# Feature order k*128+p for the input projections of a two-layer fp32 trunk, conditioning sums by transposes, gate and value units in two transfers

## The diff under test

Feature k*128+p instead of p*8+k lies on partition p for all input projections, the router, the norm scales and `c`. So `xn` is read in blocks of 128 adjacent elements, and `c` and the four norm scales are loaded in pieces of 4 bytes; the scales move behind the fourth unit of the stream and get a semaphore apart from `c`. The sums of the conditioning become four 128x128 transposes of `acc` (in place of 8 matmuls) and a VectorE sum over 128 elements. A gate and value unit (A or B) is loaded by two transfers of 512 KB, one for the gate columns and one for the value columns, and the counts of the semaphores follow.

```diff
             def columns(w, b, half):
 
-                return w.rearrange("(p k) n -> p k n", p=P)[:, 4 * half:4 * half + 4, 512 * b:512 * b + 512]
+                return w.rearrange("(k p) n -> p k n", p=P)[:, 4 * half:4 * half + 4, 512 * b:512 * b + 512]
...
                 half = int(kind == "B")
-                src = gate_up.rearrange("(p k) (g n) -> p (k g) n", p=P, g=2)
-                sp.dma_start(dst[:].rearrange("p (k n) -> p k n", k=8),
-                             src[:, 8 * half:8 * half + 8, 256 * s:256 * s + 256]).then_inc(full, 16)
-
-
-            for k in range(4):
-                g = t[("mix_norm_g", "ffn_norm_g")[k % 2]][k // 2]
-                sp.dma_start(vecs[:, 8 * k:8 * k + 8], g.rearrange("(p k) -> p k", p=P)).then_inc(s_vec, 16)
-            sp.dma_start(vecs[:, 32:40], t["c"].rearrange("a (p k) -> p (a k)", p=P)).then_inc(s_vec, 16)
+                src = gate_up.rearrange("(k p) n -> p k n", p=P)[:, 4 * half:4 * half + 4, :]
+                for g in range(2):
+                    sp.dma_start(dst[:].rearrange("p (k g n) -> p k g n", k=4, g=2)[:, :, g, :],
+                                 src[:, :, FFN * g + 256 * s:FFN * g + 256 * s + 256]).then_inc(full, 16)
+
+
+            sp.dma_start(vecs[:, 32:40], t["c"].rearrange("a (k p) -> p (a k)", p=P),
+                         allow_slow_non_contiguous=True).then_inc(s_c, 16)
...
+                if n == 3:
+                    for k in range(4):
+                        g = t[("mix_norm_g", "ffn_norm_g")[k % 2]][k // 2]
+                        sp.dma_start(vecs[:, 8 * k:8 * k + 8], g.rearrange("(k p) -> p k", p=P),
+                                     allow_slow_non_contiguous=True).then_inc(s_vec, 16)
...
                 if part in (2, 5):
                     dst, src = (gate1 if part == 2 else gate2)[:, 512 * half:512 * half + 512], bank[ADA_BANK][:]
+                    V.tensor_copy(dst, src).then_inc(mod_ready, 1)
                 else:
                     i = {0: 0, 1: 1, 3: 2, 4: 3}[part]
-                    rows = slice(64 * half, 64 * half + 64)
-                    dst, src = mods[rows, layer, i, :], bank[ADA_BANK][rows, 0:KT]
-                V.tensor_copy(dst, src).then_inc(mod_ready, 1)
+                    V.reduce_sum(mods[:, layer, i, 4 * half:4 * half + 4],
+                                 bank[ADA_BANK][:].rearrange("p (k n) -> p k n", k=4), AX.X).then_inc(mod_ready, 1)
...
             def tile_of(a, c, kt):
 
-                return a[:, c, :].rearrange("p (q k) -> p k q", k=KT)[:, kt, :]
+                return a[:, c, P * kt:P * kt + P]
...
                 else:
-                    rows = slice(64 * (k % 2), 64 * (k % 2) + 64)
-                    cols = a.rearrange("p (q k) -> p k q", k=KT)
-                    for kt in range(KT):
-                        last = mm(bank[ADA_BANK][rows, kt:kt + 1], cols[:, kt, :], ones[:, 0:1], start=True, stop=True)
+                    for q in range(4):
+                        last = tr(bank[ADA_BANK][:, P * q:P * q + P], a[:, P * q:P * q + P], ident)
                     last.then_inc(acc_summed, 1)
```

More of the change, by code:

```diff
@@ L98, with stream_loads @@
 SLOT_ORDER = [(N_DENSE + i) % DENSE_RING for i in range(DENSE_RING)] + [9, 10]
+LOADS = {"A": 2, "B": 2, "D": 1, "G": 2}
+MOE_KINDS = [kind for _, kind, _ in FFN_ORDER]
+def stream_loads(n):
+    if n >= N_DENSE:
+        return LOADS[MOE_KINDS[n - N_DENSE]]
+    unit = STREAM[n]
+    if unit[0] == "W" and W_FFN <= unit[1] < W_RET_IN:
+        return LOADS[FFN_ORDER[unit[1] - W_FFN][1]]
+    return 1
 SPATIAL_BANKS = [(5, 6), (5, 6), (0, 1), (5, 6)]
@@ L220, in trunk @@
             sem(n) for n in ("acc0_zero", "acc0_used", "acc_summed", "mod_ready", "row_summed"))
-        s_cst, s_x, s_vec, s_ws, s_pos, s_invf, s_decay, s_wr, s_fing, s_out = (
-            sem(n) for n in ("s_cst", "s_x", "s_vec", "s_ws", "s_pos", "s_invf", "s_decay", "s_wr", "s_fing", "s_out"))
+        s_cst, s_x, s_c, s_vec, s_ws, s_pos, s_invf, s_decay, s_wr, s_fing, s_out = (
+            sem(n) for n in ("s_cst", "s_x", "s_c", "s_vec", "s_ws", "s_pos", "s_invf", "s_decay", "s_wr", "s_fing", "s_out"))
         ln_full = [sem(f"ln_full{i}") for i in range(2)]
@@ L326, in _ @@
                                  allow_slow_non_contiguous=True).then_inc(s_pos, 16)
-                    sp.dma_start(wr[:], t["moe_w_router"][0].rearrange("(p k) n -> p k n", p=P)).then_inc(s_wr, 16)
+                    sp.dma_start(wr[:], t["moe_w_router"][0].rearrange("(k p) n -> p k n", p=P)).then_inc(s_wr, 16)
                     sp.dma_start(brow[:], t["moe_b_router"][0:1, :].to_broadcast([P, NE])).then_inc(s_wr, 16)
@@ L370, in raw_times @@
         def raw_times(n):
-            return 16 * (n // DENSE_RING + 1)
+            return 16 * sum(stream_loads(m) for m in range(n % DENSE_RING, n + 1, DENSE_RING))
         def moe_raw_times(k, u, experts):
-            before = sum(1 for n in range(N_DENSE) if n % DENSE_RING == k) if k < DENSE_RING else 0
-            return experts * (16 * FU // MOE_RING) + 16 * (before + u // MOE_RING + 1)
+            before = sum(stream_loads(n) for n in range(N_DENSE) if n % DENSE_RING == k) if k < DENSE_RING else 0
+            mine = [LOADS[kind] for kind in MOE_KINDS][u % MOE_RING::MOE_RING]
+            return experts * (16 * sum(mine)) + 16 * (before + sum(mine[:u // MOE_RING + 1]))
         @block.scalar
@@ L446, in down_hi @@
                                      copy).then_inc(at_hi, 1)
-            act.wait_ge(s_vec, 80)
+            act.wait_ge(s_c, 16)
             nc.scalar.activation(sc[:], vecs[:, 32:40], ACT.Silu).then_inc(sc_ready, 1)
@@ L806, in norm_scale @@
                 dve.wait_ge(mod_ready, 12 * layer + (4 if not second else 10))
-                dve.wait_ge(s_vec, 80)
+                dve.wait_ge(s_vec, 64)
                 link(V.tensor_scalar(mulv[:], mods[:, layer, 2 * second + 1, :], 1.0, None, ALU.add))
```

## The computation

```python
sc = jax.nn.silu(c)
for i in range(DEPTH):
    mod = sc @ ada_w[i] + ada_b[i]                       # 1024 -> 6 * 1024
    sh1, s1, g1, sh2, s2, g2 = [m[:, None, :] for m in jnp.split(mod, 6, axis=-1)]
    h = rmsnorm(x, mix_norm_g[i]) * (1.0 + s1) + sh1
    y = chunked_sgu(h, ...) if i % 2 == 0 else retention(h, ...)
    x = x + g1 * y
    h = rmsnorm(x, ffn_norm_g[i]) * (1.0 + s2) + sh2
    y = swiglu(h, w_gate_up, w_down) if i % 2 == 0 else moe_swiglu(h, ...)
    x = x + g2 * y
return rmsnorm(x, final_norm_g)

def moe_swiglu(h, w_router, b_router, w_gate_up, w_down):
    logits = (t @ w_router).astype(jnp.float32) + b_router.astype(jnp.float32)
    top_v, top_i = lax.top_k(logits, TOP_K)
    ...
    for e in range(N_EXPERTS):
        y = y + gates[:, e:e + 1] * swiglu(t, w_gate_up[e], w_down[e])
```

## Baseline

| | us |
|---|---|
| median of 3 runs | 1567.15 |
| lowest and highest run | 1565.61, 1570.23 |
| span of the profiled execution, first to last instruction | 1570.6 |
| TensorE busy (matmuls), share of the span | 1466.1 (93%) |
| VectorE busy | 1257.6 (80%) |
| ScalarE busy | 834.1 (53%) |
| share of TensorE in the chain that ended last | 84% |
| share of VectorE in it | 9% |

### Profiler output for the unedited kernel

How to read it: one execution, slowest core, us unless ns; L and a number is a source line. 1 busy time by engine, 2 the same in 40 slices (tenths; PEclk the granted TensorE clock), 3 DMA queues, 4 the chain that set the end, 5 groups by cost and what they waited for, 6 DMA issues and landing times.

```text
span 1570.6 us, 18760 instructions
## 1 busy us (share of the span) xinstructions
PE 1466.1 (93%) x6487; PEld 1202.7 (77%) x6487; DVE 1257.6 (80%) x1483; ACT 834.1 (53%) x752; POOL 97.3 (6%) x46
## 2 busy tenths in 40 slices
PE   4899978999979999978999999999999999999994
PEld 2787756888857777767888888888888888888883
DVE  5999666666779945876989989899898998998986
ACT  1442333333333325434767667677675776776753
POOL 0035020000023122000000000000000000000000
PEclk9899988999989999988999999999999999999997
DMA  9988646666536764754999989999999899999941
GB/s 333 358 299 268 200 146 214 221 231 218 205 118 223 265 216 165 268 175 148 358 313 350 368 297 350 318 342 372 297 353 362 302 357 310 345 368 300 352 158 42
DMA packets 287764, 427.37 MB, mean 272 GB/s; under 512 B 7984, under 2 KB 211768, under 8 KB 287712
## 3 DMA queue, kind: packets, MB, share of 16 engines
q1 hardware_dynamic: 286896, 424.03, 79.2%
q0 software_dynamic: 816, 2.69, 0.7%
HBM read 425.64 MB, written 1.05 MB: 272 GB/s over the span
## 4 chain that ended last, share of the span: by engine, by line
PE 84%; DVE 9%; issue 3%; ACT 3%; DMA 1%; SPq 0%; DVEq 0%; ACTq 0%
PE bank L1247 17%; PE bank L1249 17%; PE bank L1248 17%; PE bank L1265 7%; PE bank L1267 7%; PE bank L1266 7%; PE bank L1532 4%; DVE acc L759 2%; PE bank L1327 2%; PE bank L1426 1%; DVE x_sb L857 1%; ACT hi L403 1%; DVE lo L736 1%; DVE val_t L819 1%; DMA x_sb<-in_x 1%
## 5 line engine op out<-in xcount | busy, mean ns | idle before, releaser
L1125 DVE TENSOR_TENSOR lo<-raw,hi 128x2048 fp32r<-128x2048 f32 x261 | 594.8, 2291 | 85.4 <-ACT hi L403 78.1
L403 ACT ACTIVATE hi<-raw 128x2048 fp32r<-128x2048 f32 x261 | 500.5, 1921 | 169.4 <-PE bank L1249 137.8
L1247 PE MATMUL bank<-hi,h_hi 128*128 128x512 f32 x1200 | 485.4, 405 | 33.1 <-DVE h_lo L827 14.8
L1248 PE MATMUL bank<-lo,h_hi 128*128 128x512 f32 x1200 | 478.0, 398 | 0.0
L1249 PE MATMUL bank<-hi,h_lo 128*128 128x512 f32 x1200 | 477.8, 398 | 0.0
L1247 PEld LDWEIGHTS bank<-hi,h_hi 128*128 128x128 f32 x1200 | 232.3, 194 | 86.0 <-DVE h_lo L827 15.3
L397 ACT ACTIVATE hi<-raw 128x2048 fp32r<-128x2048 f32 x92 | 175.8, 1915 | 186.8 <-PE bank L1249 115.3
L1248 PEld LDWEIGHTS bank<-lo,h_hi 128*128 128x128 f32 x1200 | 232.6, 194 | 49.4 <-issue 1.7
L1249 PEld LDWEIGHTS bank<-hi,h_lo 128*128 128x128 f32 x1200 | 231.6, 193 | 49.9
L1265 PE MATMUL bank<-hi,a_hi 128*128 128x512 f32 x568 | 233.4, 411 | 5.1 <-DVE a_lo L953 3.1
L1267 PE MATMUL bank<-hi,a_lo 128*128 128x512 f32 x568 | 224.3, 395 | 0.0
(11 more groups left out here) (174 smaller groups left out, 821.0 us busy)
## 6 DMA issues: line engine op xcount, KB each, us to landing
raw<-in_moe_w_gate_up SPq DMA_DIRECT2D x176, 1024.0 KB, 6.8
raw<-in_moe_w_down SPq DMA_DIRECT2D x88, 1024.0 KB, 6.7
raw<-in_ada_w SPq DMA_DIRECT2D x48, 1024.0 KB, 5.2
raw<-in_ret_w_in SPq DMA_DIRECT2D x24, 1024.0 KB, 6.7
raw<-in_ffn_w_gate_up SPq DMA_DIRECT2D x22, 1024.0 KB, 5.4
raw<-in_sgu_w_in SPq DMA_DIRECT2D x16, 1024.0 KB, 12.7
raw<-in_ffn_w_down SPq DMA_DIRECT2D x11, 1024.0 KB, 4.9
raw<-in_sgu_w_out SPq DMA_DIRECT2D x8, 1024.0 KB, 4.9
```

The lines of the kernel that those rows point to most:

```text
L403: nc.scalar.activation(hi[w % SPLIT_RING][:], raw[k][:], copy).then_inc(split_hi, 1)
L1125: V.tensor_tensor(lo[w % SPLIT_RING][:], raw[k][:], hi[w % SPLIT_RING][:].bitcast(f32), ALU.subtract).then_inc(units_dve, 1)
L1247: mm(bank[b][:], ah, wh[:, cols], start=kt == 0, stop=False)
L1248: mm(bank[b][:], ah, wl[:, cols], start=False, stop=False)
```

## A guess before measuring

The prediction took TensorE, 99.6% busy in the expert stage, half of the run, as the limit. Its terms -26 - 4 - 15 + 3 + 5 gave -37 us, 1530 us, between 1508 and 1552 in 8 cases of 10.

## On the chip

Change in run time: -3.8%.

| | us |
|---|---|
| before, median of 4 runs | 1567.65 |
| after, median of 4 runs | 1508.19 (1507.06 to 1510.44) |
| ratio, 95% interval | 0.9623 [0.9609, 0.9637] |
| span of the profiled execution, before / after | 1570.6 / 1508.7 |
| TensorE busy | 1466.1 / 1396.2 |

What follows compares the result with a forecast made beforehand.

Steps and rivals of the forecast that it cites:

- the largest term: Expert stage: the gather's matmuls, 69.2 us busy with strided xn, would take 43 us with adjacent operands, about 26 us off.
- the loss at the start: Kernel start: 5,120 pieces of 4 bytes go through full queues; estimated 5 us lost, not measured by any row.
- The pitch: Gather in the expert stage: 150 ns per matmul with adjacent operands, in place of 240 ns.
- The separate 4 us for the transposes of `xn`: Transposes of xn: 64 strided at 195 ns each against 128 ns for adjacent ones; 4 us off.
- The conditioning sums: Conditioning: 256 small matmuls, 33.2 us, become 64 transposes, 8 us; 25 us leave TensorE, 15 counted.
- 3 us back for the new VectorE sum: Conditioning on VectorE: 16 sums of 128x512 take at most 11 us, of which 3 us counted on the path.
- the discount for VectorE: Conditioning stages: VectorE also sets the pace, so only 15 of the 25 us leaving TensorE were counted.
- The way to slower: Expert stage: DMA falling from 339 to some 315 GB/s would lengthen 770 us by 7%, about 1590 us; slower overall 0.05.

## Looking back

### Why the prediction was right on the direction and low on the size

The prediction forecast 37 us less, 1530 us, with a range of 1508 to 1552. The kernel took 59.5 us less, 1508.19 us, at the very edge of that range. The direction and the largest term came from the mechanism that the runs bear out; two terms were too small and the loss at the start did not come.

**The main cause is the strided reading of the loaded operand in the gather.** The prediction said that the matmuls that gather an expert's tokens (288 records in the profile, two for each of 144 matmuls), which load `xn` with a stride of 8 elements, lie on the path of a stage where TensorE is 99.6% busy, and that adjacent elements would make them cheaper. With this alone changed (the normalisation writes `xn` in the new order, all weights and sums stay as before) the kernel took 1531.39 us against 1566.67, 35.3 of the 59.5 us, and the gathers' busy time fell from 69.2 to 35.2 us. In one gather at the full clock a load of 128 adjacent fp32 columns takes 192 ns, a strided one 335 ns, each for the same number of columns. The Trainium skill, "SBUF — State Buffer", section "Door 1: The DMA port swizzle", says that memory is read in lines of 16 bytes and that each access to a new line pays, so that four fp32 elements is the widest free stride; a stride of 8 is 32 bytes, and these two durations agree; no run here has a stride between 1 and 8. The Trainium skill's "TensorE: Matmul & The Clock Gate", section "LDWEIGHTS (loading the stationary operand)", times a load by its columns alone; here the stride added 143 ns at equal columns, and the measurement decides.

**The pitch was a mis-sized term, read from rows that don't show one.** The prediction took 150 ns for each gather record from 16 products of the same form in the retention (2.4 us busy), and so counted 26 us. But they come in runs of four between other work, and the last of a run counts with its whole 275 ns; inside a run they start 109 to 112 ns apart. In eight of the nine gathers of the new kernel the starts lie 112 ns apart, where the strided ones lay 238 ns apart. Most of the first gather runs at a granted clock of 0.50, at 213 ns, and with it the mean busy time is 126 ns. The separate 4 us for the transposes of `xn` were hardly there (12.5 to 11.3 us busy): the prediction put their 195 ns each down to the stride, but 32 of the 64 ran at a clock of 0.50, and at the full clock they already started 111 to 114 ns apart within a run, against 109 ns with adjacent elements. Taken together, 30 us were counted and 35.3 measured.

**The conditioning sums: half the size, a wrong discount and no term for the clock.** The conditioning adds an accumulator over the partitions 16 times on TensorE. The prediction counted 25 us off TensorE, of which 15 on the path, since VectorE also sets the pace there, and 3 us back for the new VectorE sum. With the sums alone put back to their old form in the new kernel it took 1531.0 us against 1508.19: 22.8 us for a net 12. Two steps failed. First, the discount for VectorE: TensorE was busy 22.5 us less with the sums, and with the old sums put back the stages ahead of the experts took 21.4 us longer in the profile, so nearly all of it came through. Second, no term stood for the clock: behind three of the four old sums of 2.1 us in the dense SwiGLU the granted clock fell to 0.50, which cost 1.7 us each time; behind sums of 0.6 to 1.1 us in the same place it stayed at 1.00. Three such falls are 5.1 us, and with 5.9 us less of busy time in the four sums they make up 11.0 of the 11.8 us that this stage gained. Why the clock falls there was not tested apart from the form of the sums. The VectorE sum itself cost nothing to be seen: with 8 small matmuls and a small copy in its place, VectorE was busy 9.5 us less and the kernel took 1508.97 us.

**What made the old sums dear was not what the change replaces.** The transposes bring nothing over 8 small matmuls that load adjacent elements and write the two halves of the output rows in turn (1508.97 us). The old form had two burdens, the stride of 8 and eight matmuls in a row to the same 64 rows; either alone costs about 5 us (1514.48 and 1513.7 us), both together 22, the falls of the clock included. With both the sums are busy 130 ns for each matmul record, against 70 with the stride alone, 74 with the equal rows alone and 43 with neither. The step from 130 to 70 ns came at loads and matmuls of the same duration (about 215 and 260 ns), so it is their overlap that changed and not their length. Why equal output rows cost so much was not tested.

**The start: wrong sign.** The prediction estimated 5 us lost through 5,120 pieces of 4 bytes, the norm scales and `c`; no row gave that figure, and no run shows such a loss. The scales do hold the issuing queue for 13.0 us, in four issues of 0.58 to 5.05 us, but x is now issued ahead of them and arrives some 4 us sooner, and the first transposes start 1.9 us sooner in all. The Trainium skill, "DMA: Bandwidth & Descriptors", section "Rules for kernel authors", says that a last dimension that isn't contiguous becomes one descriptor per element. The packets agree: under 512 B there were 7,984 before, 11,152 with the two transfers alone and 16,528 with the whole change, and the last step of 5,376 has room for the 5,120 pieces and little else. Moving the loads of the scales five units later let the first transposes start 2.8 us sooner and left the time at 1508.16 us.

**The way to slower did not come.** The prediction feared that the DMA engines, at a share of 1.00 and 339 GB/s, would be slower with the new order of rows or twice the transfers. In the new kernel they move 349 GB/s in the expert stage, and no engine is seen to wait for them there; the two transfers alone in the old kernel gave a ratio of 1.0007 [0.9996, 1.0018]. A share of 1.00 was not a limit here. And since `xn` alone (1531.39 us) and the whole change with the old sums (1531.0 us) agree, the order of the weight rows and the scales together are worth nothing that can be measured.

The account: 35.3 us for `xn`, 22.8 us for the sums, 1.4 us for all the rest, which is within the spread of the runs.

### What to carry to other kernels

Look at what TensorE loads before what it streams: in the gathers an fp32 matmul record whose loaded operand is read with a stride of 8 elements came 238 ns after the one before it, in place of 112, and here the layout of the contraction index that makes it adjacent cost nothing that could be measured, as the weights are loaded in rows anyway. Small matmuls in a row were cheapest here when they loaded adjacent elements and wrote the two halves of the output rows in turn. A short stretch of small matmuls in a full TensorE stream can cost as much again through the clock (2.1 us of sums, then 1.7 us lost), so compare the granted clock right behind it, not only its busy time. And take the distance between records from the starts inside a run: busy time divided by the count gave 150 ns where the starts lay 110 ns apart.

### What was not expected of the hardware

- The two burdens on small loads: with 64 loaded columns and one moving column a matmul record was busy 43 ns (adjacent elements, alternating output halves), 74 ns (adjacent, same half), 70 ns (stride of 8, alternating) and 130 ns (stride of 8, same half). The last is the only one of the four whose sums were followed by a fall of the clock in the dense SwiGLU.
- The clock fell behind 2.1 us of sums in the old form although TensorE did not idle there, and stayed at 0.50 for about 3.4 us (1.7 us lost each time).
- The strided gather doesn't get slower with the clock: in the first gather of the kernel before, the records start 239 to 241 ns apart at a granted clock of 0.50 and 237 to 240 ns at 1.00. With adjacent elements they start 213 ns apart at 0.50 and 112 ns at 1.00, so the stride costs about 27 ns at the lower clock and 126 ns at the full one.
- Three of the four issues of 1,024 pieces of 4 bytes held their queue for 3.6 to 5.1 us while weight loads were in flight, the fourth for 0.58 us; the first such load (of `c`), with nothing in flight, took 0.45 us.
- VectorE's normalisation of 128x1024 took 1150 ns with a strided read and 753 ns with an adjacent one.
